# Loading the second block's memory during the heavy experts, and storing each expert's output with a row count of its own

### Which function is being tuned?

```python
def hier_moe(h, ...):                      # first block, 256 tokens, float32
    ...                                    # ids: two experts a token, gates: their weights
    for e in range(N_EXPERTS):             # 32 experts, 1024 -> 512 -> 1024
        a = jax.nn.silu(hf @ w_e_gate[e]) * (hf @ w_e_up[e])
        out = out + gates[:, e:e + 1] * (a @ w_e_down[e])
    return out.reshape(b, t, d)

def second_block(x, mem, positions, ...):
    cos, sin = rope_tables(positions)      # used by the first layer's attention
    ...
        h = rms_norm(x, ev_norm[j])
        x = x + even_mixer(h, cos, sin, ...)
        x = x + mem_cross_attention(rms_norm(x, xa_norm_x[layer]), mem, xa_norm_mem[layer],
                                    xa_w_q[layer], xa_w_kv[layer], xa_w_o[layer])
```

### What was edited?

The memory is loaded into another area (`mem_first`) as soon as the pass of rank 3 has been stored, and the positions with it, straight into the place where their float form is made. The constants are loaded behind the four indirect reads, once the squares of the memory have been summed, because they lie over `mem_first`. The angles follow when the constants have landed. The GpSimd loops are written out, and each pass stores min(128, 512/(m + 1) - 128 part) rows: 42 for the second pass of rank 2, then 128, 102, 85, 73, 64, 56, 51, 46, 42, 39, 36, 34, 32, 30, 28, ... down to 16 for ranks 30 and 31. No arithmetic changes.

```diff
@@ -233,7 +233,7 @@
         rstd_two = rstd[:].unsqueeze(1).broadcast_to([P, 2, T])
         rcol = sm[:, 0, 20:22]
 
-        mem = chunks(0, 8)
+        mem, mem_first = chunks(0, 8), chunks(44 * T, 8)
         mem_early = chunks(8 * T, 8)
         early_h = over("early_h", 16 * T, [P, DC, T], F32R)
         early_l = over("early_l", 24 * T, [P, DC, T], F32R)
@@ -243,7 +243,7 @@
         put = c2[:, T + QK:T + 3 * QK].rearrange("p (a b) -> p a b", a=2)
         freq = c2[:, T + 3 * QK:T + 3 * QK + 2]
         icnt = c2[:, T + 3 * QK + 2:].rearrange("p (g t) -> p g t", g=4)
-        posi, posf = area(23 * T, T), area(53 * T, T)
+        posf = area(53 * T, T)
         mem_rstd = area(52 * T, T)
 
 
@@ -1964,7 +1964,7 @@
 
                 def mem_high(a):
                     for c in (2 * a, 2 * a + 1):
-                        last = nc.scalar.activation(xh[:, c, :], mem[:, c, :], ACT.Copy, scale=vcol("xa_m0", c))
+                        last = nc.scalar.activation(xh[:, c, :], mem_first[:, c, :], ACT.Copy, scale=vcol("xa_m0", c))
                     last.then_inc(xh_ready, 1)
                     st["split"] += 1
 
@@ -2147,7 +2147,7 @@
 
             ahead(u_kv[0][0])
             for b in range(2):
-                last = nc.scalar.activation(mem_sq[:, 4 * b:4 * b + 4, :], mem[:, 4 * b:4 * b + 4, :], ACT.Square)
+                last = nc.scalar.activation(mem_sq[:, 4 * b:4 * b + 4, :], mem_first[:, 4 * b:4 * b + 4, :], ACT.Square)
             last.then_inc(mem_sq_there, 1)
             act.wait_ge(mem_sq_there, 1)
             memory_out(0, 0)
@@ -2775,7 +2775,7 @@
                     st["split"] += 1
                     dve.wait_ge(xh_ready, st["split"])
                     for c in (2 * a, 2 * a + 1):
-                        last = v.scalar_tensor_tensor(out=xl[:, c, :], in0=mem[:, c, :], scalar=vcol("xa_m0", c),
+                        last = v.scalar_tensor_tensor(out=xl[:, c, :], in0=mem_first[:, c, :], scalar=vcol("xa_m0", c),
                                                       in1=xh[:, c, :].bitcast(F32), op0=ALU.mult, op1=ALU.subtract)
                     last.then_inc(xl_ready, 1)
 
@@ -3463,49 +3463,40 @@
             g.tensor_copy(xc_h[:, :, PAIRS_OUT:], wide_zeros).then_inc(tails_set, 1)
             g.tensor_copy(xc_l[:, :, PAIRS_OUT:], wide_zeros).then_inc(tails_set, 1)
 
-            def row_start(s, i=None):
-                at = start_i[0:1, s:s + 1] if i is None else start_i[0:1, bass.ds(i * LOOP + s, 1)]
-                return pool.value_load(at, min_val=0, max_val=PAIRS_OUT)
-
-            def rows_of(m):
-
-                return P if m < HEAVY else SLOTS if m < FEW else SLOTS // 2
-
-            def store(s, n, i=None):
-
-                row = row_start(s, i)
-                pool.wait_ge(r_y, (0 if i is None else i * LOOP) + s + 1)
+            def row_start(s):
+                return pool.value_load(start_i[0:1, s:s + 1], min_val=0, max_val=PAIRS_OUT)
+
+            def rows_of(m, part):
+
+                return min(P, PAIRS_OUT // (m + 1) - part * P)
+
+            def store(s, n):
+
+                row = row_start(s)
+                pool.wait_ge(r_y, s + 1)
                 pool.sem_inc(store_go, 1)
-                if i is not None or s >= 1:
-                    pool.wait_ge(y_stored, (0 if i is None else i * (16 * LOOP)) + 16 * s)
+                if s >= 1:
+                    pool.wait_ge(y_stored, 16 * s)
                     pool.sem_inc(store_go, 1)
                 pool.dma_start(compact[bass.ds(row, n), :], y_out[s % 2][0:n, :]).then_inc(y_stored, 16)
 
             pool.wait_ge(starts_there, 1)
-            for m in range(HEAVY):
-                for s in passes(m):
-                    store(s, P)
-            for first, end in ((HEAVY, FEW), (FEW, TILES - 3)):
-                assert (end - first) % LOOP == 0
-                with pool.Fori(0, (end - first) // LOOP) as i:
-                    for m in range(first, first + LOOP):
-                        store(passes(m)[0], rows_of(m), i)
-            pool.wait_ge(win_h, PASSES - 2)
-            pool.wait_ge(win_l, PASSES - 2)
-            pool.dma_start(mem, kview(t["memT"])).then_inc(mem_landed, 16)
-            store(PASSES - 3, rows_of(TILES - 3))
-            pool.wait_ge(mem_landed, 32)
-            pool.dma_start(c2, t["const2"]).then_inc(second_landed, 16)
-            pool.dma_start(posi.bitcast(I32), t["positions_2"].partition_broadcast(P)).then_inc(second_landed, 16)
-            store(PASSES - 2, rows_of(TILES - 2))
-            pool.wait_ge(second_landed, 32)
-            link(g.tensor_copy(posf, posi.bitcast(I32)))
-            store(PASSES - 1, rows_of(TILES - 1))
+            for m in range(TILES):
+                for part, s in enumerate(passes(m)):
+                    store(s, rows_of(m, part))
+                if m == TWICE:
+                    pool.wait_ge(gath_mm, 16)
+                    pool.dma_start(mem_first, kview(t["memT"])).then_inc(mem_landed, 16)
+                    pool.dma_start(posf.bitcast(I32), t["positions_2"].partition_broadcast(P)).then_inc(second_landed, 16)
             pool.wait_ge(y_stored, 16 * PASSES)
             for tt in range(2):
                 for k in range(2):
                     pool.indirect_dma_start(y_back[:, 2 * tt + k, :], None, compact[0:PAIRS_OUT, :],
                                             bass.IndirectOffsetOnAxis(rows_i[:, tt, k:k + 1], 0)).then_inc(y_landed[2 * tt + k], 16)
+            pool.wait_ge(mem_squared, 1)
+            pool.dma_start(c2, t["const2"]).then_inc(second_landed, 16)
+            pool.wait_ge(second_landed, 32)
+            link(g.tensor_copy(posf, posf.bitcast(I32)))
 
             two_pi_hi, magic = 6.28125, 12582912.0
             two_pi_lo = 2 * np.pi - two_pi_hi
```

### Where does the old version spend its time?

One profiled execution on the slowest core, in us unless ns is written; L12 is line 12 of the kernel. 1 busy time (PEld: TensorE's weight loads), 2 busy tenths in 40 slices (PEclk: granted clock), 3 DMA queues, 4 the chain that ended last, 5 costly groups with the idle time before them and its releaser, 6 DMA issues.

```text
span 1674.6 us, 27905 instructions
## 1 busy us (share of the span) xinstructions
PE 1626.1 (97%) x10552; PEld 1426.8 (85%) x10552; DVE 1325.7 (79%) x1514; ACT 1035.5 (62%) x1153; POOL 81.1 (5%) x94
## 2 busy tenths in 40 slices
PE   7999999999999999999998989999999999999998
PEld 7999999888887677777767978999999999998887
DVE  6577878855799999999986897687767879687776
ACT  5355765645789999999986464454344394453443
POOL 0000000000000000000006210000000020000000
PEclk9999999999999999999998999999999999999999
DMA  9643344366899999999998434446554565445650
GB/s 323 209 140 102 102 151 130 134 252 214 302 415 418 422 422 423 422 422 423 422 412 282 145 126 137 140 152 221 180 188 153 162 201 177 128 163 177 199 175 25
DMA packets 186667, 393.24 MB, mean 235 GB/s; under 512 B 6992, under 2 KB 151120, under 8 KB 162000
## 3 DMA queue, kind: packets, MB, share of 16 engines
q1 hardware_dynamic: 181600, 374.32, 61.1%
q0 software_dynamic: 4976, 17.67, 2.8%
HBM read 381.34 MB, written 10.62 MB: 234 GB/s over the span
## 4 chain that ended last, share of the span: by engine, by line
PE 65%; DVE 14%; DMA 10%; ACT 5%; issue 5%; POOL 0%; SPq 0%; DVEq 0%; ACTq 0%; POOLq 0%
PE ps L956 9%; DMA raw<-w_e_up_dram 8%; DVE wlo L2411 7%; PE ps L1142 6%; PE ps L962 5%; PE ps L669 4%; PE ps L674 4%; PE ps L670 4%; PE ps L971 4%; PE ps L1091 3%; PE ps L1097 3%; PE ps L1093 2%; ACT whi L1686 2%; PE ps L687 1%; PE ps L688 1%
## 5 line engine op out<-in xcount | busy, mean ns | idle before, releaser
L2411 DVE TENSOR_TENSOR wlo<-raw,whi 128x2048 fp32r<-128x2048 f32 (+2 forms) x358 | 810.5, 2278 | 138.3 <-ACT whi L1686 131.2
L1686 ACT ACTIVATE whi<-raw 128x2048 fp32r<-128x2048 f32 (+2 forms) x358 | 675.3, 1890 | 298.1 <-PE ps L962 113.7
L1091 PE MATMUL ps<-whi,xh 128*128 128x512 f32 x528 | 160.3, 396 | 0.0
L956 PE MATMUL ps<-xb,whi 128*128 128x512 f32 x672 | 160.2, 391 | 0.0
L669 PE MATMUL ps<-xh,whi 128*128 128x256 f32 x608 | 151.7, 289 | 4.6 <-DVE arena L2493 2.6
L670 PE MATMUL ps<-xl,whi 128*128 128x256 f32 x608 | 149.0, 285 | 0.0
L956 PEld LDWEIGHTS ps<-xb,whi 128*128 128x128 f32 x672 | 124.1, 188 | 24.3
L1097 PE MATMUL ps<-wlo,xh 128*128 128x512 f32 x528 | 143.3, 396 | 1.4 <-DVE wlo L2411 1.4
L669 PEld LDWEIGHTS ps<-xh,whi 128*128 128x128 f32 x608 | 117.7, 194 | 6.0 <-DVE arena L2493 3.0
L1097 PEld LDWEIGHTS ps<-wlo,xh 128*128 128x128 f32 x528 | 97.2, 188 | 29.5 <-DVE wlo L2411 9.6
L670 PEld LDWEIGHTS ps<-xl,whi 128*128 128x128 f32 x608 | 117.9, 194 | 0.3
(11 more groups left out here) (509 smaller groups left out, 3184.5 us busy)
## 6 DMA issues: line engine op xcount, KB each, us to landing
raw<-w_e_gate_dram SPq DMA_DIRECT2D x64, 1024.0 KB, 10.1
raw<-w_e_up_dram SPq DMA_DIRECT2D x64, 1024.0 KB, 10.3
raw<-w_e_down_dram SPq DMA_DIRECT2D x64, 1024.0 KB, 10.3
raw<-ffn_w_gate_up_dram SPq DMA_DIRECT2D x44, 1024.0 KB, 5.1
raw<-w_in_dram SPq DMA_DIRECT2D x30, 1024.0 KB, 5.9
raw<-ffn_w_down_dram SPq DMA_DIRECT2D x22, 1024.0 KB, 4.9
raw<-xa_w_kv_dram SPq DMA_DIRECT2D x16, 1024.0 KB, 5.5
raw<-xa_w_q_dram SPq DMA_DIRECT2D x8, 1024.0 KB, 5.1
```

What stands on the lines that cost most here:

```text
L956: nc.tensor.matmul(ps[:, bank + b, :], wh[:, k, b * P:b * P + P], xb[:, k, :, :].rearrange("p a t -> p (a t)"), start=k == 0, stop=False, ...
L1091: nc.tensor.matmul(o, h[:, k, :], wh[:, k, :], start=part == 0 and k == 0, stop=False)
L1686: nc.scalar.activation(whi[u % HL][:, 0:n], raw[u % RAW][:, 0:n], ACT.Copy).then_inc(hi_ready, 1)
L2411: v.tensor_tensor(wlo[u % HL][:, 0:n], raw[u % RAW][:, 0:n], whi[u % HL][:, 0:n].bitcast(F32), ALU.subtract).then_inc(lo_ready, 1)
```

### How long did it take before?

| | |
|---|---|
| median of three runs | 1675.37 us (1675.02 to 1677.21) |
| the profiled execution: its own time, its span | 1676.23 us, 1674.6 us |
| TensorE busy, VectorE busy, ScalarE busy, GpSimd busy | 1626.1, 1325.7, 1035.5, 81.1 us |
| stores of expert rows: 512 KB, 256 KB, 128 KB | 10, 8, 17; median 7.9, 6.3, 5.4 us to landing |
| loads of expert weights, 1 MB each | 192; median 10.1 to 10.3 us to landing |
| second block's constants, 785 KB; positions, 128 KB | 7.3 us to landing, each |

### Faster or slower?

New time over old: 1.0026, so close to no change.

The kernel became slower: 1680.79 us median of seven runs (1678.17 to 1681.83) against 1675.02 us (1671.26 to 1677.21), a ratio of 1.0026 with a 95% interval of 1.0017 to 1.0036. The profiled execution's span went from 1674.6 to 1679.5 us. A profile read shows one execution, so differences well under 1 us in it carry little.

A forecast was written before the change was run, and what follows sets the result against it. The prediction took the DMA engines to bound the light experts: experts ending 3.6 to 5.6 us earlier, reads perhaps 1 us forward, angles taking back 0 to 1.5 us, net about 4 us less: 1671.4 us, range 1668.0 to 1675.8.

The forecast's parts named there:

- The step that failed: Angle chain on GpSimd: starts once the late constants land, ends near 932 us, taking back 0 to 1.5 us.
- the 4 us of gain: Whole kernel: net forecast saving of about 4 us, after the angles take back 0 to 1.5 us.
- Bytes put into the heavy stretch cost nothing.: Heavy experts: DMA share 0.66 at 243 GB/s leaves room, so loading the memory there adds no time.
- The experts end 3.6 to 5.6 us earlier.: End of the experts: 2.5 us from the memory moved out, plus 1.1 to 3.1 us from smaller stores.
- The 2.5 us for the memory taken out of the last tiles: DMA-bound light stretch: the memory, issued at 859.65 us, leaves it; 1.05 MB at 423 GB/s save 2.5 us.
- The reads about 1 us forward, because the constants no longer compete.: Behind the experts: constants no longer compete with the next weights, which may bring the output rows about 1 us forward.
- Few DMA engines for uneven row counts.: Light experts' stores: 23 rows on one engine take 3.6 us instead of 0.2, stalling weights; about 1677 us, chance 0.25.

### Why was the prediction wrong?

**The main cause.** The change loads the second block's constants behind the four indirect reads, so the angle chain on GpSimd starts and ends later, and VectorE waits for it, not for its values but because its next result lies in the chain's scratch area. In the changed kernel VectorE stood idle for 5.5 us ahead of its first statistics step, which began at 937.56 us instead of 932.76 (932.84 in the chain of waits), and the span ended 4.9 us later. This is shown from both sides: with that wait taken away and everything else of the change kept, the ratio to the old kernel was 0.9998 (0.9989 to 1.0007) instead of 1.0026 (1.0017 to 1.0036); with the constants alone moved behind the reads in the old kernel it was 1.0035 (1.0022 to 1.0048).

**The step that failed.** The prediction saw this wait, and let the angles end near 932 us, just under VectorE's step at 932.84 us, so that they would only use up slack and take back 0 to 1.5 us. The landing of the constants was foreseen well (near 911 us; the cast behind it began at 911.79). The length was not: it was carried over as 20.4 us from the place where the chain ran before, and it measured 25.1 us in its new place, 25.0 us where the constants alone were moved, and 25.1 us where VectorE no longer waited for it. Those 4.7 us, added to a chain that already had no slack left, are the loss against the old kernel.

The forecast of 1671.4 us was missed by 9.4 us, so a second step failed too: the 4 us of gain did not come. Taking the wait away gave back 0.28% (4.7 us); loading the memory earlier still, behind the expert of rank 0, gave another 0.21% (3.5 us, ratio 0.9977). That this ratio is the forecast's (1671.4 / 1675.37 = 0.9976) is partly luck: one saving of the sum never came (the last tiles, below), and the wait was taken out whole.

**Why the chain is longer there.** Before, it ran from 902.5 to 922.9 us, and VectorE was busy for 1.28 us of the 10 us from 900 to 910, waiting for the rows to come back; over the whole chain it was busy for 12.6 of 20.4 us. In the changed kernel it ran from 912.3 to 937.4 us, beside VectorE's sums and its splits of weights into a high and a low part, with VectorE busy for 19.6 of 25.1 us. From the kernel before, and below it from the changed kernel (start, us, instruction):

```profile
905.43 0.85 POOL L3518 TENSOR_SCALAR arena<-arena 96x256 f32<-96x256 f32 x1
915.04 0.85 POOL L3518 TENSOR_SCALAR arena<-arena 96x256 f32<-96x256 f32 x1
928.36 4.49 DVE L2411 TENSOR_TENSOR wlo<-raw,whi 128x2048 fp32r<-128x2048 f32 x2
```

```profile
917.72 2.53 POOL L3512 TENSOR_TENSOR arena<-arena 96x256 f32<-96x256 f32 x1
920.34 1.97 POOL L3511 TENSOR_SCALAR arena<-arena 96x256 f32<-96x256 f32 x1
...
927.15 4.88 DVE L2411 TENSOR_TENSOR wlo<-raw,whi 128x2048 fp32r<-128x2048 f32 x2
928.02 2.32 POOL L3509 TENSOR_SCALAR arena<-arena 96x256 f32<-96x256 f32 x1
...
932.83 0.74 POOL L3512 TENSOR_TENSOR arena<-arena 96x256 f32<-96x256 f32 x1
933.65 0.85 POOL L3511 TENSOR_SCALAR arena<-arena 96x256 f32<-96x256 f32 x1
```

While VectorE ran two splits in 4.88 us from 927.15, two GpSimd instructions took 2.32 us each; the first of them, the subtraction of a constant (L3509, before L3518), took 0.85 us both times that it stands in the old kernel's chain. The same pair of splits took 4.49 us in the old kernel, where the angles had ended before it. The changed kernel's trace holds a comparison of its own: the chain goes through the same steps twice, for the sine and for the cosine, and the last five of them took 8.4 us in sum the first time, beside VectorE's splits and sums (917.72 to 926.47), and 4.2 us the second time (932.83 to 937.41), when VectorE stood idle. The DMA engines do not explain it: their share was 1.05 during the first 7.9 us of the old chain, and 0.35 over the whole of the new one. The Trainium skill, "SBUF — State Buffer", section "SBUF: two separate sides", says that a VectorE operation with two inputs in SBUF and a GpSimd operation that reads SBUF lock each other out of a shared pair of ports for a whole instruction. The trace agrees, since 2.32 us is nearly the length of one such split (4.88 / 2 = 2.44 us). Where VectorE no longer waited and ran its statistics step, which has no operation with two inputs in SBUF, beside the chain's last three instructions, these took 2.66 us, as with VectorE idle (2.65), so it is not any work of VectorE that slows them. No run took VectorE's splits away beside the same chain, so the lock itself rests on these rows and the page, while the lengths are measured.

**"Bytes put into the heavy stretch cost nothing."** This step, on loading the memory during the heavy experts (ranks 0 to 6), failed as well. It was read from a stretch with a DMA share of 0.66 (400 to 440 us), but the load was issued at 464.88 us, where the share is 0.90 and then 1.0 (in the old kernel 1.00 from 464 to 475 us). Between the stores of ranks 3 and 8 the changed kernel lost 2.46 us, close to what 1.18 MB of memory and positions take at 421 GB/s (2.8 us). With the load behind rank 0 instead, issued at 397.69 us where the old kernel's share was 0.64 (395 to 405 us), the same distance was 86.04 us, against 85.95 in the old kernel, and the ratio came to 0.9977 with the angles' wait away as well.

**"The experts end 3.6 to 5.6 us earlier."** From the store of rank 3 to the last one they took 0.3 us longer. The saving by smaller stores was of the right size: 2.1 us between ranks 8 and 28, where 1.1 to 3.1 us were given for all light ranks (7 to 31). The 2.5 us for the memory taken out of the last tiles did not appear: from rank 28 to the last store both kernels took 33.1 to 33.2 us. There the granted clock of TensorE fell to 0.83 between 880 and 890 us, where the old kernel had 1.00, and the last 24 matmuls of the experts, in the chain of waits, took 7.27 us instead of 5.71. So the clock took back about 1.6 us, an estimate; the other 0.9 us is not explained. With the row counts alone, the memory still in the last tiles, two such groups took 7.28 us each at 0.93 and 0.83, and the same last stretch took 36.5 us.

**The reads about 1 us forward, because the constants no longer compete.** The size came out, but this was luck as far as the reason goes: VectorE's second sum of the returned rows began at 908.74 us instead of 910.39, 1.65 us earlier. The reason is not borne out: with the row counts alone changed and the constants where they had been, it began at 908.42 us, and with the constants alone moved it began at 911.54, later than before (the last store, too, was 1.6 us later there). What brought the rows forward stays open. VectorE's sums and splits behind it then took 0.8 us longer than before (23.3 us against 22.5, to the end of the last split), and the wait for the angles took the rest.

**Few DMA engines for uneven row counts.** This was named as the strongest way not to end faster, and it was not what happened: stores of 23 and of 24 rows both landed in 5.3 us, where 23 rows on one engine were estimated at 3.6 us instead of 0.2, and 73 rows landed in 6.6 to 7.2 us, against 7.1 to 7.3 for 85. The Trainium skill, "DMA: Bandwidth & Descriptors", section "Why a DMA increments its semaphore by 16 and not by 1", has a rule of the largest divisor up to 16, by which 23 rows would go to one engine, and an exception by which some GpSimd copies are dealt out over the 16 engines in whole rows. These landings speak against the rule here and agree with the exception.

### What carries over to other kernels?

A chain of small instructions that is moved has to be costed with the engines that it will run beside, not by its old length: this one went from 20.4 to 25.1 us. Ask which wait it feeds, and whether that wait is for a value or only for a buffer; here a scratch area of its own removed a wait of 5.5 us. Whether a load is free has to be read from the DMA share at its own moment of issue: behind rank 3, where the old kernel's share was 1.00, it cost 2.5 us, behind rank 0, where it was 0.64, nothing that could be seen.

### What did the runs show of the hardware that was not expected?

GpSimd and VectorE took longer side by side: one GpSimd subtraction of a constant over 96 x 256 elements took 0.85 us in the old kernel and 2.32 us beside VectorE's splits, and the same pair of splits took 4.49 us without (in two kernels) and 4.88 to 5.03 us with the angles beside it (in four).

TensorE's clock fell in the last tiles of the changed kernel, and took back part of what was saved on the DMA engines. Four 512-column matmuls took 1.08 to 1.13 us there up to 877 us; TensorE then ran 16 small ones, stood idle for 1.43 us, and from 880.59 us three groups of four took 1.42 to 1.91 us before they were back at 1.08, at a granted clock of 0.83 (the mean of 880 to 890 us, between its levels of 2.4 and 1.2 GHz). The old kernel had the same pause of 1.43 us and kept 1.00 through that stretch, but fell to 0.83 and 0.66 between 900 and 920 us, where the changed one kept 1.00. Why the fall comes at one place or the other stays open.
